# Residual additions, sums of squares and memory keys in the second block of a two-block transformer kernel

### What is the reference?

```python
def rmsnorm(x, g):
    return x * lax.rsqrt(jnp.mean(x * x, axis=-1, keepdims=True) + 1e-6) * g

def second_block(x, mem, ...):                       # x (512, 1024), mem (256, 1024)
    h = hybrid_mixer_2(rmsnorm(x, norms[0]), w_in, w_out, ...)   # its last step: merged @ w_out
    x = x + rmsnorm(h, norms[1])                     # residual 1
    h = memory_attention(rmsnorm(x, norms[2]), rmsnorm(mem, mem_norm), mem_wq, mem_wkv, mem_wo)
    x = x + rmsnorm(h, norms[3])                     # residual 3
    h = swiglu(rmsnorm(x, norms[4]), ffn_wg, ffn_wu, ffn_wd)
    x = x + rmsnorm(h, norms[5])                     # residual 5
    return x

def memory_attention(h, mem_n, wq, wkv, wo):
    q = h @ wq                                       # 4 heads of 64
    k, v = split(mem_n @ wkv)                        # "memk" and "memv" of the kernel
    ...                                              # softmax attention over 256 memory tokens
    return o @ wo
```

### What was edited?

The summand of the residuals goes to bank 6 of PSUM in place of a temporary in SBUF, and the token factor that they use to bank 7. The squares for the norm ahead of the feed-forward are added by VectorE behind each lo, with one product of ones at the end. The memory keys are made one tile after the other, with the ones product of residual 1 between the two tiles, and ScalarE takes that sum ahead of reading the keys.

```diff
-        rstds = [rstd, ar(8192, 512)]
+        rstds = [rstd, ar(8192, 512), ps[:, 7, :]]
+        summand = ps[:, 6, :]
...
-            linear("memk", range(2), KD, hhi, hlo, 0, "memk_read", "mem", n=MEM)
+            pe.wait_ge(sem("lo"), SPLITS["mem"] + KD)
+            linear("memk", [0], KD, hhi, hlo, 0, "memk_read", n=MEM)
             norm_product("sum_w2", KD)
+            linear("memk", [1], KD, hhi, hlo, 0, "memk_read", n=MEM)
             linear_tokens("memv", 256, hhi, hlo, "memv_read", nt=2)
...
             linear_summed([((("fg", 0), 0), "fg_read"), ((("fg", 0), 1), "fg_read"),
-                           ((("fu", 0), 0), "fu_read"), ((("fu", 0), 1), "fu_read")], by_tiles, hhi, hlo, "n4", "sum_n4")
+                           ((("fu", 0), 0), "fu_read"), ((("fu", 0), 1), "fu_read")], by_tiles, hhi, hlo, "n4", "sum_n4",
+                          added=True)
...
                 square_for("sum_w2", k, Y[:, k, :])
+            rstd_of("sum_w2", D, slot=2)
             for m in range(2):
                 evacuate(("memk", m), mk[:, m, :], "memk_read", w=MEM)
-            rstd_of("sum_w2", D)
...
-            rstd_of("sum_mo", D)
+            rstd_of("sum_mo", D, slot=2)
             for k in range(KD):
                 hi_of("n4", k, hhi[:, k, :], src=X[:, k, :], ready=("res3", k + 1), gain=col("norms", 32 + k))
-                squares_of(1, lambda _: X[:, k, :])
+                square_for("sum_n4", k, X[:, k, :])
...
-            rstd_of("sum_fd", D)
+            rstd_of("sum_fd", D, slot=2)
...
                 for k in range(KD):
-                    t = tmp[k % 2]
-                    run(V.scalar_tensor_tensor(t, Y[:, k, :], col("norms", 8 * n + k), rstd, op0=ALU.mult, op1=ALU.mult),
-                        "rstd_used" if k == KD - 1 else "step")
-                    run(V.tensor_tensor(X[:, k, :], X[:, k, :], t, ALU.add), name)
+                    run(V.scalar_tensor_tensor(summand, Y[:, k, :], col("norms", 8 * n + k), rstds[2],
+                                               op0=ALU.mult, op1=ALU.mult), "rstd_used" if k == KD - 1 else "step")
+                    run(V.tensor_tensor(X[:, k, :], summand, X[:, k, :], ALU.add), name)
                     if then and k:
                         then(k - 1)
...
-            residual(3, "res3",
-                     lambda k: lo_of("n4", k, hlo[:, k, :], hhi[:, k, :], X[:, k, :], gain=norm_gain(4)(k)))
+            def n4_split(k):
+                lo_of("n4", k, hlo[:, k, :], hhi[:, k, :], X[:, k, :], gain=norm_gain(4)(k))
+                add_squares_behind("sum_n4", k)
+
+            residual(3, "res3", n4_split)
```

### What does the profiler show before the change?

The page is one execution under the profiler, slowest core; times in us unless marked ns, Lnnn a source line. Parts: engine busy times, 40 slices in busy tenths (PEclk is TensorE's granted clock), DMA queues, the critical chain, the costliest instruction groups (busy, mean ns, idle before and its releaser), DMA issues. The chain is left out here.

```text
span 1871.1 us, 20764 instructions
## 1 busy us (share of the span) xinstructions
PE 1676.8 (90%) x7782; PEld 1318.3 (70%) x7782; DVE 949.8 (51%) x1439; ACT 489.4 (26%) x927; POOL 1015.0 (54%) x945
## 2 busy tenths in 40 slices
PE   4999798998979969999997989999897799999995
PEld 2778576776758747777876777666574578888884
DVE  7784654198692462224455733865456533133134
ACT  2201222213342130114544521433444420010011
POOL 2767554255726606866973355232374177777772
PEclk9999798799999979999998999999898899999998
DMA  9455211024213014425544542101121013223211
GB/s 363 149 198 198 97 64 68 23 79 157 91 45 113 23 57 145 147 70 179 182 158 177 203 133 82 46 23 46 45 91 68 23 68 112 91 90 113 91 68 45
DMA packets 32694, 197.54 MB, mean 106 GB/s; under 512 B 3735, under 2 KB 7591, under 8 KB 10964
## 3 DMA queue, kind: packets, MB, share of 16 engines
q1 hardware_dynamic: 26040, 179.57, 26.5%
q10 hardware_dynamic: 5836, 14.03, 2.2%
q0 software_dynamic: 720, 2.62, 0.4%
HBM read 190.90 MB, written 7.66 MB: 106 GB/s over the span
## 5 line engine op out<-in xcount | busy, mean ns | idle before, releaser
L2529 POOL TENSOR_TENSOR b_wlo<-b_raw,b_whi 128x512 fp32r<-128x512 f32 x516 | 705.6, 1374 | 69.9 <-ACT b_whi L1528 34.4
L2523 POOL TENSOR_SCALAR b_whi<-b_raw 128x512 fp32r<-128x512 f32 x420 | 314.7, 749 | 750.7 <-PE ps L443 629.5
L441 PE MATMUL ps<-b_hhi,b_whi 128*128 128x512 f32 (+1 forms) x1112 | 451.1, 406 | 25.0 <-DVE b_hlo L1732 8.7
L442 PE MATMUL ps<-b_hlo,b_whi 128*128 128x512 f32 (+1 forms) x1112 | 440.6, 396 | 0.0
L443 PE MATMUL ps<-b_hhi,b_wlo 128*128 128x512 f32 (+1 forms) x1112 | 439.9, 396 | 0.0
L441 PEld LDWEIGHTS ps<-b_hhi,b_whi 128*128 128x128 f32 x1112 | 214.4, 193 | 89.5 <-issue 39.1
L443 PEld LDWEIGHTS ps<-b_hhi,b_wlo 128*128 128x128 f32 x1112 | 214.1, 193 | 45.8
L442 PEld LDWEIGHTS ps<-b_hlo,b_whi 128*128 128x128 f32 x1112 | 214.2, 193 | 44.9 <-issue 2.4
L441 PE MATMUL ps<-b_ahi,b_whi 128*128 128x512 f32 x432 | 176.4, 408 | 11.2 <-DVE b_alo L1732 6.0
L442 PE MATMUL ps<-b_alo,b_whi 128*128 128x512 f32 x432 | 171.5, 397 | 0.0
L443 PE MATMUL ps<-b_ahi,b_wlo 128*128 128x512 f32 x432 | 171.1, 396 | 0.0
(11 more groups left out here) (343 smaller groups left out, 2127.2 us busy)
## 6 DMA issues: line engine op xcount, KB each, us to landing
b_raw<-in_stream SPq DMA_DIRECT2D x165, 1024.0 KB, 4.8
bias_near<-bias_vectors ACTq DMA_DIRECT2D x1, 2298.0 KB
b_x<-in_xT SPq DMA_DIRECT2D x1, 2048.0 KB, 13.1
b_x<-in_xT ACTq DMA_DIRECT2D x1, 2048.0 KB, 7.7
h_tokens<-b_y ACTq DMA_DIRECT2D x1, 2048.0 KB, 11.7
b_arena<-in_cw ACTq DMA_DIRECT2D x1, 2048.0 KB, 7.3
out<-b_x SPq DMA_DIRECT2D x8, 256.0 KB, 2.0
bias_compressed<-bias_vectors ACTq DMA_DIRECT2D x1, 1024.0 KB
```

The lines of the kernel that those rows point to most:

```text
L441: pe.matmul(o, ahi_, bhi_, start=start, stop=False)
L442: pe.matmul(o, ahi_, blo_, start=False, stop=False)
L2523: nc.gpsimd.tensor_scalar(whi[:, s, c], raw[:, r, c], 1.0, 1.0, ALU.mult, ALU.mult)\
L2529: nc.gpsimd.tensor_tensor(wlo[:, s, c], raw[:, r, c], whi[:, s, c].bitcast(F32), ALU.subtract)\
```

### How long did it take before?

| | |
|---|---|
| time, median of 3 | 1864.66 us (1862.91 to 1872.71) |
| profiled execution, its own time | 1873.27 us |
| profiled execution, span | 1871.1 us |
| mean granted clock of TensorE | 0.94 |
| busy: TensorE / GpSimd / VectorE / ScalarE | 90% / 54% / 51% / 26% |

### Did it help?

The edit saved 0.77% of the run time.

| | before | after |
|---|---|---|
| median, same chips | 1872.78 us (14 runs) | 1856.64 us (14 runs) |
| ratio after to before | | 0.9923, interval 0.9906 to 0.9939 |
| profiled execution, span | 1871.1 us | 1854.5 us |

The change makes the kernel 0.77% faster (0.61% to 0.94%); of the 1864.66 us first measured that is 14.4 us (11.4 to 17.5). The forecast was 10.3 us and 1854.5 us.

A forecast was written before the change was run, and what follows sets the result against it. The prediction took VectorE to set the pace in residual 1 and, after the change, in the feed-forward's first tiles. Gains of 3.8, about 6 and 0.5 us sum to 10.3 us, giving 1854.5 us, range 1848 to 1861.

The forecast's parts named there:

- Residual 1: Residual 1 beside GpSimd: PSUM operations near 0.7 us each, a tile near 2.9 us for 4.05; queries end 3.8 us earlier.
- The earlier sum: Before residual 1: the sum's product, placed between the key tiles, comes about 2.4 us earlier, not all of it won.
- Weights 1.5 us earlier: At the start of the queries: less contention brings GpSimd's weights, awaited until 1403.1, forward by perhaps 1.5 us.
- First tiles of the feed-forward: Start of the feed-forward: without ones products per tile, VectorE sets the pace at about 3.05 us for 3.62; 6 us earlier.
- Last residual: At the last residual: eight products drop from 0.75 to about 0.69 us each, 0.5 us in all.
- strongest way to the other side: Three residuals, 48 operations: summand in PSUM costs VectorE about 0.4 us more each, cancelling the gain; about 1874 us.

### Why the kernel got faster, and where the prediction was wrong

The kernel became 0.77% faster (0.61% to 0.94%), about 14 us, for two reasons of like size. First, with the summand and the token factor of a residual in PSUM, VectorE's work on residual 1 is no longer drawn out beside GpSimd's splitting of weights: that edit alone took the stretch from the first matmul of the memory keys to the end of the queries from 39.5 to 32.0 us. Second, TensorE sets the pace of the first tiles of the feed-forward, before and after, and without their ones products a tile takes it 2.72 us in place of 3.62: the stretch from the first matmul there to VectorE's first read of the gate took 32.2 to 33.3 us in three kernels with the products and 25.7 to 27.0 in four without, 6.3 us less where TensorE's clock did the same. The third part, the sum for residual 1 between the two key tiles, works against the first: on top of it the queries ended 2.4 us later (34.4 us for 32.0). Measured from the first key matmul to the first read of the feed-forward's gate, the three parts make 6.9, 6.3 and minus 1.3 us, and the whole change 11.9.

- **Direction and time.** The forecast was 1854.5 us, 10.3 us less, with a range of 1848 to 1861 us. The measured ratio makes 14.4 us (11.4 to 17.5). Direction and range held; the sum was too small.
- **Residual 1: right mechanism, wrong sizes.** The forecast took 0.7 us for each of the two operations with a PSUM operand, and 1.6 us for the lo, which still reads two tiles of SBUF: 2.9 us a tile, and 3.8 us won by the end of the queries. It called GpSimd as busy in the feed-forward as here, but its busy share before the change is 73% there (337.4 us from the first read of the gate) and 95% in residual 1; the 0.7 us came true all the same. The two operations took 0.76 and 0.69 us, but seven of the eight lo 0.75 to 0.86 and one 1.81, and a tile 2.4 us. With two of three operations out of the way it was mostly GpSimd's operation that was drawn out beside the lo, 1.06 us where 0.62 is its short case. With the PSUM operands alone the gain here was 7.5 us, with the whole change 5.1. The step that failed is the sum: weights 1.5 us earlier, at 1401.6, and 2.3 us a tile from there, as forecast, would start the last ones product near 1418.5 in place of 1425.50, 7 us earlier and not 3.8 (an estimate from these figures and the 0.8 us that lie between the weights and the first ones product). That 3.8 comes near 5.1 is luck: the gain was twice as large, and the earlier sum took part of it back.
- **The earlier sum: the step that failed in sign.** The forecast put the sum's product 2.4 us earlier and counted part of this as won. It let residual 1 begin 2.5 us earlier, and with the operands in PSUM it cost 2.4 us by the end of the queries; only with them in SBUF was it worth 0.8 us (38.7 us for 39.5). TensorE can't begin the second product of the queries before GpSimd has split its weights. With residual 1 starting early, three of its lo operations fell beside short operations of GpSimd on those weights, which took 1.06 to 1.11 us instead of 0.62, and the weights came 16.25 us after the first key matmul instead of 15.5. TensorE was idle for 2.56 us, and behind that its granted clock fell to 0.50, so that the first query tile took 3.9 us instead of 2.2. With the keys as before, or with ScalarE alone back in its old order so that residual 1 began 3 us later, the clock stayed at 1.00 and the queries ended after 31.9 to 32.0 us. Two executions with the early residual and the PSUM operands gave 34.4 us each, three without it 31.9 to 32.0. About 1.1 us came back at the start of the feed-forward, where the three kernels with the early residual had 6 or 7 matmuls at the lower clock and the four others 12; no run shows why the clock rose sooner there. The times can't show any of this: the whole change and the change without the key part both came to a ratio of 0.992.
- **Weights 1.5 us earlier.** The forecast named GpSimd's weights as the limit of the queries' start, which they are, and expected them 1.5 us earlier for less contention. They came 0.86 us earlier with the whole change (17.11 to 16.25 us after the first key matmul), and 1.6 with the key part undone (15.5).
- **First tiles of the feed-forward: right size, wrong pace.** The forecast let VectorE set the new pace at 3.05 us a tile and took 6 us as won. VectorE did take 3.03 us a tile, but it was ahead and TensorE never waited for it: TensorE worked without a break up to the single ones product, at 2.72 us a tile in place of 3.62, and started the last tile 1.11 us after VectorE had finished its lo. What is won is seven ones products at 0.90 us, 6.3 us, and kernels with and without these products differ by 6.2 to 6.4 us where the same number of matmuls ran at the lower clock. By the forecast's pace eight tiles at 3.05 us for 3.62 would make 4.6 us (an estimate from its figures), so the 6 us came near for another reason than the one given. Between the two profiles it was 7.3, but 1.0 of that is the clock, with 12 matmuls at the lower clock before and 7 after: with TensorE setting the pace, each of these five costs 0.2 us, as they start 0.43 us apart and not 0.23.
- **Last residual: wrong.** The forecast took its products from 0.75 to 0.69 us, 0.5 us in all. A product took 0.76 us, a tile 1.51 us as before. The 691 ns behind the forecast were of an operation with two operands; the product of a residual also multiplies with a column, and with factor and result in PSUM it took 756 ns, where 751 had been its undisturbed time. The forecast's strongest way to the other side, 0.4 us more for each operation that writes or rereads the summand in PSUM, did not come either: the two operations took 756 and 691 ns, where 751 and 691 were undisturbed.
- **Not in the sum.** Between the queries and the feed-forward it took 0.5 us more, and no run shows why. The last sum came 0.7 us sooner, which is mostly the chance of one execution: its ones product ran at a granted clock of 0.61 before and of 1.00 after, and VectorE's wait ahead of the last residual, 3.29 us before and 2.59 after, was 3.20 to 3.54 us in four of the five other kernels. The timed gain of 14.4 us (11.4 to 17.5) is above the 12.6 us that the two profiles show from the keys on; the interval holds both.

The Trainium skill (SBUF — State Buffer, Who interferes with whom) says that a VectorE instruction with two SBUF inputs contends with a GpSimd instruction that reads SBUF, its second input coming through a read interface that both share, and that issue order decides who blocks. The trace agrees on both counts: with both tiles in SBUF the operations of residual 1 took 0.98 to 1.68 us beside GpSimd, those with one tile in PSUM 0.69 and 0.76; and where the lo, started first, took 0.86 us, GpSimd's operation took 1.06; and the one lo that started just behind GpSimd's operation (1402.80 and 1402.79) took 1.81.

### What carries over to other kernels?

Where VectorE and GpSimd work side by side and the profile shows VectorE's operations with a short and a long duration in turn, try one of their two inputs in an idle bank of PSUM; look for the gain only in stretches where GpSimd works, for in the others there was none. Before something is started earlier, look at what the next consumer waits for last: here it was GpSimd's weights, which the early work delayed, and behind TensorE's longer wait its clock fell. Before a pace is read from the slower of two engines, look whether the other ever waits for it: over eight tiles VectorE at 3.03 us a tile stayed ahead of TensorE at 2.72, because its lead at the start was larger than what it lost. Where one execution differs from the next by more than an effect, measure the effect between two events of the same execution.

### What did the runs show of the hardware that was not expected?

- Behind an idle time of 2.29 us for weights TensorE's clock stayed at 1.00 (two kernels), and it fell to 0.50 behind 2.56 us (two kernels) and 3.68 us (one). With two idle pieces of 0.7 us it stayed up; with two of 2.66 and 1.00 us, in the kernel before, it fell. With the whole change the fall cost 1.6 us in the first query tile.
- A Ln and an Exp of 128x512 on ScalarE took 0.66 and 0.58 us with the factor in PSUM, and 0.69 and 0.63 us with it in SBUF.
- VectorE's addition of two 128x512 tiles took 691 ns with both in SBUF while GpSimd stood still, and 691 with one in PSUM: by itself the place of the operand made no difference.
